# The first layer of two compressions with its weights as the stationary operand

**Trace summary.** One profiled execution on the slowest core, in us unless ns is written; L12 is line 12 of the kernel. 1 busy time (PEld: TensorE's weight loads), 2 busy tenths in 40 slices (PEclk: granted clock), 3 DMA queues, 4 the chain that ended last, 5 costly groups with the idle time before them and its releaser, 6 DMA issues.

```text
span 1298.6 us, 19062 instructions
## 1 busy us (share of the span) xinstructions
PE 1212.6 (93%) x7186; PEld 1062.1 (82%) x7186; DVE 896.1 (69%) x1832; ACT 611.7 (47%) x1057; POOL 555.4 (43%) x335
## 2 busy tenths in 40 slices
PE   4899988787989689999999999999999999999996
PEld 2778877674767579999999999999888888888885
DVE  5678645685447642699958889999666666656666
ACT  2455433333343342544456666565555555545553
POOL 0968745675431300688877777767500000000000
PEclk9899989888977889999999999999999999999999
DMA  9977754344513033355655455545476676656664
GB/s 375 404 320 309 310 208 165 130 166 181 195 66 118 32 115 125 117 191 182 181 177 162 152 161 162 163 149 160 144 230 195 226 224 216 194 192 194 194 191 151
DMA packets 54523, 244.28 MB, mean 188 GB/s; under 512 B 6944, under 2 KB 7328, under 8 KB 42016
## 3 DMA queue, kind: packets, MB, share of 16 engines
q1 hardware_dynamic: 54000, 242.34, 54.6%
q10 hardware_dynamic: 432, 0.72, 0.2%
HBM read 240.94 MB, written 2.10 MB: 187 GB/s over the span
## 4 chain that ended last, share of the span: by engine, by line
PE 87%; DVE 6%; POOL 2%; ACT 2%; issue 1%; DMA 1%; SPq 0%; ACTq 0%; POOLq 0%; DVEq 0%
PE bank L1490 9%; PE bank L1487 9%; PE bank L1486 9%; PE banks L1526 4%; PE bank L1526 4%; PE banks L1532 4%; PE bank L1529 4%; PE bank L1532 4%; PE banks L1529 4%; PE banks L1100 3%; PE banks L1500 3%; PE bank L1100 2%; PE banks L1105 2%; PE banks L1109 2%; PE bank L1105 2%; POOL wq_low_r L719 2%
## 5 line engine op out<-in xcount | busy, mean ns | idle before, releaser
L748 POOL TENSOR_TENSOR split_r<-ring,split_r 128x1024 fp32r<-128x1024 f32 x128 | 307.7, 2404 | 160.1 <-ACT split_r L974 160.0
L974 ACT ACTIVATE split_r<-ring 128x1024 fp32r<-128x1024 f32 x256 | 269.1, 1052 | 180.2 <-PE bank L1490 180.2
L1486 PE MATMUL bank<-h_high_r,split_r 128*128 128x256 f32 x1024 | 251.3, 283 | 1.7 <-ACT split_r L974 1.7
L1487 PE MATMUL bank<-h_low_r,split_r 128*128 128x256 f32 x1024 | 251.2, 283 | 0.0
L2090 DVE TENSOR_TENSOR split_r<-ring,split_r 128x1024 fp32r<-128x1024 f32 x128 | 156.8, 1225 | 65.6 <-ACT split_r L974 65.6
L1486 PEld LDWEIGHTS bank<-h_high_r,split_r 128*128 128x128 f32 x1024 | 196.3, 192 | 1.9 <-issue 1.9
L1487 PEld LDWEIGHTS bank<-h_low_r,split_r 128*128 128x128 f32 x1024 | 196.4, 192 | 0.0
L719 POOL TENSOR_TENSOR wq_low_r<-G,G_r 128x512 fp32r<-128x512 f32 (+1 forms) x104 | 133.5, 1318 | 67.2 <-ACT G_r L809 67.2
L752 POOL TENSOR_TENSOR small<-small 128x1 f32<-128x1 f32 x2 | 1.5, 759 | 359.0 <-DVE small L2116 359.0
L1490 PE MATMUL bank<-h_high_r,split_r 128*128 128x256 f32 x1024 | 143.7, 283 | 0.2 <-POOL split_r L748 0.2
L1028 ACT ACTIVATE gs_r<-G 128x256 fp32r<-128x256 f32 x128 | 53.5, 418 | 172.5 <-PE bank L1532 172.5
(11 more groups left out here) (433 smaller groups left out, 2263.7 us busy)
## 6 DMA issues: line engine op xcount, KB each, us to landing
ring<-in_down SPq DMA_DIRECT2D x128, 512.0 KB, 3.5
ring<-in_up SPq DMA_DIRECT2D x128, 512.0 KB, 3.6
G<-in_ada SPq DMA_DIRECT2D x32, 1024.0 KB, 10.2
G<-in_in SPq DMA_DIRECT2D x32, 1024.0 KB, 7.1
G<-in_out SPq DMA_DIRECT2D x8, 1024.0 KB, 7.0
G<-in_wq SPq DMA_DIRECT2D x8, 1024.0 KB, 6.1
tab<-in_ada SPq DMA_DIRECT2D x4, 1024.0 KB, 6.1
G<-in_poolup SPq DMA_DIRECT2D x2, 1024.0 KB, 5.9
```

What stands on the lines that cost most here:

```text
L748: pool.tensor_tensor(wsplit[:, j % SPLIT, 1, :], raw[:, j % RAW, :], wsplit[:, j % SPLIT, 0, :].bitcast(F32), ALU.subtract).then_inc(low_r ...
L974: nc.scalar.activation(wsplit[:, n % SPLIT, 0, :], raw[:, n % RAW, :], ACT.Copy).then_inc(high_ready, 1)
L1486: mm(o, w[0][:, c, :], h_high[:, c, :], start=(c == 0), stop=False)
L1487: mm(o, w[0][:, c, :], h_low[:, c, :], start=False, stop=False)
```

**Timings so far.**

| | before |
|---|---|
| median of 3 runs | 1299.76 us (1292.68 to 1315.62) |
| profiled execution, its own time | 1300.41 us |
| its span in the trace | 1298.6 us |
| PE busy | 1212.6 us (93%) |
| PE weight loads busy | 1062.1 us (82%) |
| DVE busy | 896.1 us (69%) |
| ACT busy | 611.7 us (47%) |
| POOL busy | 555.4 us (43%) |
| mean granted PE clock | 0.963 |

**Computes.**

```python
def _compress(kraw, pe, w1, b1, w2):
    B, S, G, DH = kraw.shape
    ncb = (S - CMP_LEN) // CMP_STRIDE + 1
    idx = jnp.arange(ncb)[:, None] * CMP_STRIDE + jnp.arange(CMP_LEN)[None, :]
    blk = kraw[:, idx] + pe[None, None, :, None, :]
    blk = blk.transpose(0, 1, 3, 2, 4).reshape(B, ncb, G, CMP_LEN * DH)
    return jax.nn.gelu(blk @ w1 + b1) @ w2
```

**Patch.** The operands of the first layer change places. The 128x128 pieces of the weight panel are loaded as weights, and the 30 columns of the blocks are streamed. The result comes out with the hidden units on the partitions, in two halves of 30 columns. It takes 32 matmuls of 30 columns in each compression, where it took 16 of 256 columns. ACT applies bias and gelu to this bank in the step `hid` itself, at the heads of table entries 1 and 4. The steps `hidT`, which stood in entry 6, are gone, with their transposes and the ACT copies ahead of them.

```diff
-        [("rT", 0, 0), ("rT", 0, 1), ("hidT", 0), ("hidT", 1), ("sum", n, 0)],
+        [("rT", 0, 0), ("rT", 0, 1), ("sum", n, 0)],
...
-        hid_nat = tmp(4096, 2, 2, P)
...
                 elif kind == "hid":
-                    src = bank_read(act, s)[0:2 * NCMP, 0:2 * P].rearrange("p (c n) -> p c n", c=2)
-                    bank_free(nc.scalar.activation(hid_nat[0:2 * NCMP, s[1]], src, ACT.Copy), s)
-                elif kind == "hidT":
                     src = bank_read(act, s)
                     for hc in range(2):
                         ins = nc.scalar.activation(hidT[:, s[1], hc, :], src[:, hc * 30:hc * 30 + 30],
...
                     bank = bank_to_fill(pe_, s)
-                    for i in range(16):
-                        ins = mm(bank[0:2 * NCMP, 0:2 * P], blk[:, kv, i, :], w[:, i, 0:2 * P], start=(i == 0), stop=(i == 15))
-                    bank_full(ins, s)
-                elif kind == "hidT":
-                    kv = s[1]
-                    evacuated(pe_, ("hid", kv))
-                    bank = bank_to_fill(pe_, s)
                     for hc in range(2):
-                        ins = nc.tensor.transpose(bank[:, hc * 30:hc * 30 + 30], hid_nat[0:2 * NCMP, kv, hc, :],
-                                                  ident[0:2 * NCMP, 0:2 * NCMP])
+                        for i in range(16):
+                            ins = mm(bank[:, hc * 30:hc * 30 + 30], w[:, i, hc * P:(hc + 1) * P], blk[:, kv, i, :],
+                                     start=(i == 0), stop=(i == 15))
                     bank_full(ins, s)
                 elif kind == "cmpK":
-                    evacuated(pe_, ("hidT", 0))
+                    evacuated(pe_, ("hid", 0))
...
                 elif kind == "cmpV":
-                    evacuated(pe_, ("hidT", 1))
+                    evacuated(pe_, ("hid", 1))
```

**Estimate beforehand.** PE was taken to bound this stretch, through both first-layer products. Clock costs of +4.5, +4.2 and +4 us summed to +12.7, taken as +10, with 0 for transposes and table loads: 1310 us, range 1298 to 1320.

**Outcome.** Slower: a run takes 0.69% more time than it did.

| | before | after |
|---|---|---|
| median | 1298.33 us (4 runs, 1292.68 to 1315.62) | 1305.29 us (4 runs, 1304.92 to 1312.63) |
| ratio to before | | 1.0069, 95% interval 1.0047 to 1.0092 |
| profiled execution, its own time | 1300.41 us | 1304.92 us |
| its span in the trace | 1298.6 us | 1303.1 us |
| PE busy | 1212.6 us (93%) | 1219.8 us (94%) |

The change makes the kernel 0.7% slower, 7.0 us by the medians. A fourth run of the kernel before was timed beside the changed one, hence 1298.33 us where the forecast started from 1299.76. In a second timing, seven more runs of the kernel before took 1294.51 to 1301.29 us, all less than the four of the changed kernel.

The account below looks back on a forecast made before the run.

Parts of the forecast that it names:

- Fewer columns save nothing: First-layer products: 64 records of 30 columns with weight loads take 7.1 us at full clock, 0.1 us more than before.
- The size of the clock's cost: Both products and the work after each run partly at half clock: sum +12.7 us, taken as +10.
- +4.5 and +4.2 for the products: First product at half clock throughout, 14.2 us against 9.74; second at full clock perhaps 3 us, then half, 11.2 against 7.02.
- +4 for what follows: After each product, some 6 us at half clock cost about 2 us net, +4 us.
- the clock may come back sooner: Reason given for taking +10 us instead of the summed +12.7 us of clock cost.
- Nothing comes back with the transposes: Head of the four turning transposes: they lay beside a chain on DVE, so dropping them gives back about 0.
- Two gelu heads cost nothing: ACT pays two pairs of 1.28 us table loads instead of one; PE has the next unit meanwhile, so 0.
- The forecast's way to the other side: Clock holds because a long uniform run counts as busy, and earlier hidden results shorten a wait: 1298 us.

**Why the prediction was right on the whole, and where its steps missed.**

The forecast was 1310 us, within 1298 to 1320; the kernel took 1305.29 us against 1298.33, slower by 0.7%. That the two are so close is in part luck, as two errors of opposite sign partly cancel.

**The main cause.** The new form of the two products, 64 records with a weight load and only 30 streamed columns each, lowers the clock that PE is granted. In the trace after, the first product stays at half clock to its end (13.86 us against 9.74), the second falls to half after 3.7 us (10.46 against 7.02), and the stretch behind each still gets 0.56 and 0.52 of the clock (+2.3 and +3.1 us): 13.0 us in all. A wait of PE that went away at another place, and the lowered clock behind it, give back 5.9 us, so that some 7 are left. A run shows that the few columns are the cause and not the weight loads: with the same weight loads, order and banks, but the 30 columns streamed four times over, the products took 9.06 and 7.33 us, the clock came back, and the kernel took 1290.34 us, 15 us less than the changed kernel.

**Fewer columns save nothing: right.** The forecast said that 64 records with a full weight load each go at 0.111 us at full clock, so 7.1 us against 7.02. At full clock the trace after has some 34 records in 3.70 us, about 0.11 each, so this price is right. By the Trainium skill, page "TensorE: Matmul & The Clock Gate", section "LDWEIGHTS (loading the stationary operand)", a load's time goes with its columns, and its formula gives an estimate of 107 ns for 128. The trace's pace at full clock, about 0.11 us a record, agrees; at half clock the first product shows 0.217 us a record.

**The size of the clock's cost: right in the terms, then cut too far.** The terms were +4.5 and +4.2 for the products and +4 for what follows, 12.7 us. Measured on the chain are +4.1, +3.4 and +5.4, together 13.0. By the medians it is a little more: 14.7 us between the changed kernel and the old products with the turning steps moved to other heads (1290.57 us), and 13.8 between the changed kernel with two empty bank turns put back (1312.48 us) and the kernel as it was in the same timing (1298.72 us). The first two were a little too large, because a record at half clock took 0.217 us in the first product and not 0.222, and the second kept full clock for 3.7 us and not 3; the third was too small. The forecast then took only 10, because "the clock may come back sooner". It did not: in both places the first long pass behind the product ran mostly at half clock and took 3.40 and 3.61 us, where it takes 2.04 at full clock.

**Nothing comes back with the transposes: this step failed.** The forecast counted the four small transposes that turned the hidden results, saw them beside a chain that lay on DVE, and said that their going gives back about 0. It looked at their work (some 0.4 us) and not at the two turns of PSUM banks that they took. Banks 0 to 3 are handed out in turn. In the kernel before, two other steps of this head (`rT`, transposes for the retention) took banks 1 and 2, the two turning steps banks 3 and 0, and so the transposes of the attention weights (`pT`) bank 1 again. ACT works through its steps in order and empties bank 1 only after the exponentials of the next head's softmax, at 359.89 us. So PE was idle for 2.15 us, until 360.04, and then was granted 0.53 of the clock from 360 to 366 us; from `pT` to the end of the next unit it took 10.82 us against 7.48 after. Without the two turns `pT` gets bank 3, which ACT had emptied 1.8 us before PE took it. The chain after shows 2.5 us less up to `pT` and 3.3 us less behind it, 5.9 in all. Two runs show the cause: two empty bank turns put back at this head made the changed kernel 7.2 us slower (1312.48 us) and brought the wait back; the old products with the turning steps moved to other heads took 1290.57 us, 8.2 us less than the kernel before. The forecast's way to the other side had a wait that gets shorter because the hidden results come earlier. A wait did go, but for another reason: with the two empty turns it came back although no hidden result was turned there.

**Two gelu heads cost nothing: right.** The forecast counted 0 for a second pair of 1.28 us table loads. The pair is there, but each gelu load falls within a product, while ACT has to wait for its end anyway, and each load back ends before ACT waits for DVE. The kernel before with its gelus moved to two heads was faster, not slower.

So the two misses partly cancel: +10 where 13 was due, and 0 where -5.9 was due. Their true sum, 7.1 us, is what the chain shows at 378 us and near what the medians show, 7.0. The profiled pair itself ends only 4.5 us apart. What the changed kernel makes up behind 378 us lies around 410 us: from one head's transposes to the next, the trace before takes 9.81 us (406.97 to 416.78) and the trace after 6.54 (414.31 to 420.85), and the same retention matmuls stand in the chain at about twice the pace after. The same stretch took 9.81 us again with the two empty turns put back, 6.54 with the columns streamed four times over, and 8.01 with the old products and moved turning steps. So it was longest in the two kernels that had the turns, which may be why the turns cost 7 to 8 us by the medians and 5.9 on the chain up to 378 us. No run isolates why the clock was low there in one and not in the other.

**What to carry to other kernels.**

Before a small dimension is put on the streamed side, compare the pace of the weight loads: here 64 loads with 30 columns would have taken as long at full clock (about 0.11 us each) as 32 records of 256 columns (7.02 us), and they kept PE fully busy in the profile while the clock fell to half for them and for the work behind them. Where that form is wanted all the same, streaming the columns four times over cost next to nothing here (7.33 us) and kept the clock. And when steps are removed from or added to a rotation of banks, work out which step's bank the next one inherits, and when its reader empties it in that engine's own order: this was worth 7 to 8 us without touching any arithmetic.

**What the runs showed of the hardware that was not expected.**

The clock fell to half with PE busy without a pause: from 346.80 to 350.50 us PE and its weight loads were busy for all 3.70 us at 0.98 of the clock, and the next 6.70 us, as busy and with the same instructions, were granted 0.50. The Trainium skill, page "TensorE: Matmul & The Clock Gate", section "HAM oscillation — how this bites in real kernels", gives as its rule that PE should have no long idle gaps. By that rule alone the second product, with PE never idle in it, would have kept full clock and taken about 7.1 us; it took 10.46, and the measurement decides. With the same loads and 120 columns instead of 30 it took 7.33 us at full clock.

A short wait cost more than its length. In the kernel before, PE was idle for 2.15 us at the head of the turning transposes and then got 0.53 of the clock from 360 to 366 us, which cost another 3.3 us. With two empty bank turns put back in the changed kernel, 1.8 us of idle time were followed by a first pass of 3.42 us, where it took 2.04 without the wait.
